# Attention jobs in head pairs: score products back to back, gate weight parts after a pair's bias tiles and exponentials

## The chip, the core and the metric

The kernel runs on one core of one Trainium2 chip. The time is that of one execution on the device in microseconds (us); three runs before the change gave 1437.52, 1441.1 and 1442.85 us, median 1441.1 us. A profiled execution gives a trace of every engine: TensorE (PE, with its weight loads shown apart as PEld), VectorE (DVE), ScalarE (ACT), GpSimd (POOL) and SyncE (SP, which issues most DMAs).

## The reference

One encoder layer on 512 tokens of width 1024, everything in float32: a modulated RMSNorm, then two token mixers whose outputs are gated and projected, then a mixture-of-experts layer of 64 experts, then a last RMSNorm. The change is in the token mixers:

```python
proj = h @ w_in                                   # q, k, v of both mixers, and 2 x 1024 gate columns
o_a = neighbourhood_attention(q, k, v, rpb)       # 8 heads of 64
for g, (window, dilation) in enumerate(((128, 1), (512, 4), (2048, 16))):
    o_g, lse_g = dilated_window_attention(...)    # 4 heads of 64 per group
o_b = sum over g of softmax(lse)_g * o_g
gates = sigmoid(proj[..., dil_end:] + b_gate)
out = (g_a * (o_a @ w_pa) + g_b * (o_b @ w_pb)) @ w_o
```

An attention product is, per head and per tile of 128 queries, q.k over 64 channels, a bias, an exponential with its row sum, a transposition, and the product with v.

## The kernel before

The program writes every engine's instruction order out by hand; semaphores join the engines. It has these stages: modulation from `w_ada`; 30 projection units (q, k, v) of 128 columns each; the attention stage, on which the change bears; output projections; and the expert loop.

**Jobs.** The attention work is a list `JOBS` of 56 jobs. Eight are of kind "group" (dilations 16 and 4, four heads each; one job is a head with its four query tiles, each against one key tile). Sixteen are "band" (dilation 1) and 32 are "na" (neighbourhood): each is one head and one query tile t of four, against the two (t = 0 and 3) or three (t = 1 and 2) neighbouring key tiles. A job is so 512, 256 or 384 score columns wide. Before the change the tiles t = 0 to 3 of one head follow each other, then the next head. An even head has its q and k on partitions 0 to 63 and an odd head on partitions 64 to 127 of the same tiles.

**Stations of a job i.** TensorE: `scores(i)` writes bank `ps_s[i % 2]` (line 1691). VectorE: `biased_scores(i)` adds the bias and takes the row extreme into `sneg[i % 2]` (line 1147). ScalarE: the exponential into `prob[i % 2]` (lines 817 and 824), which first waits until `transposes(i - 2)` has read that buffer. TensorE: `transposes(i)` into `ps_t[i % 2]` (line 1703). VectorE: `transposed_out(i)`, a copy into `pT[i % 2]` (line 1159). TensorE: `values(i)` (line 1718). VectorE, at a head's last tile: `head_out(i)` (lines 1169, 1170 and 1173). `values` of a new head waits (`dve_o`) until the head before the last, which used the same bank, has been taken out.

**Gate products.** Between the jobs TensorE works on 16 gate units of 24 products each (line 1606; three products of rounded high and low parts for each of 8 slices). `filled(i)` says how many of the 384 are due by job i: 3 for each group job, then 7 or 8 for each job, all of them done by the last but one. The weight parts of a unit come by DMA into a ring of three, ScalarE rounds the high part (`hi_part`, line 754), GpSimd subtracts for the low part (`lo_part`, line 622), and ScalarE takes the finished unit out of its bank (`gate_out`, line 802). `gates_by(i)` says which unit's parts are to be ready.

**Bias tiles.** GpSimd writes the bias tiles into a ring of three (lines 647 and 653), one for each na job, one for each band head and each group job.

**What sets the order.** For job i before the change: TensorE goes `scores(i)`, gate products up to `filled(i + 1)`, `transposes(i - 1)`, `values(i - 2)`. VectorE goes `biased_scores(i)`, `transposed_out(i - 1)`, `head_out(i - 2)`, and at seven jobs from job 38 on a piece of `combine`, the merging of the dilated groups. ScalarE makes the high parts ahead of exponential i, GpSimd the low parts ahead of bias tile i.

## Time and profile before

| what | value |
|---|---|
| median of three runs | 1441.1 us (1437.52 to 1442.85) |
| the profiled execution's own time | 1439.01 us |
| its span in the trace | 1437.2 us |
| mean granted TensorE clock | 0.981 of full speed |
| busy TensorE (products) | 1353.8 us, 94% |
| busy VectorE / ScalarE / GpSimd | 40% / 23% / 21% |
| attention stage | 238.1 us (first score product) to 430.0 us (last value product) |

The table reads so: the span is the time from the first to the last traced instruction, the own time adds what lies around it (1.8 us). Busy time is a union of instructions; an engine that is busy all the time can still run slower than it could, because a weight load that nothing covers lies inside the busy time of the product beside it.

### The profile page before, as it was taken

The numbers are of one execution on the slowest core, as the hardware profiler recorded it, in microseconds if no ns is written. First come the engines' busy times: TensorE is split into PE (matmuls) and PEld (weight loads), VectorE is DVE, ScalarE is ACT, GpSimd is POOL, SyncE is SP. The second block draws the span as 40 slices with busy tenths as digits, with TensorE's granted clock in tenths as the row PEclk, the third lists the DMA queues.
The fourth block names the chain that finished last, engine by engine and source line by source line (L and its number), as shares of the span: only waits on it lengthen the run. The fifth ranks groups of instructions, "written<-read, shape, count | busy, mean of one in ns | idle before, by whom it ended". The sixth has DMA issues, their size and how long they took to land.

```text
span 1437.2 us, 15256 instructions
## 1 busy us (share of the span) xinstructions
PE 1353.8 (94%) x4934; PEld 787.6 (55%) x4935; DVE 578.3 (40%) x1445; ACT 334.2 (23%) x740; POOL 297.4 (21%) x257
## 2 busy tenths in 40 slices
PE   1999999999999998899999999999999999999956
PEld 1778787777774455455555555555555555555422
DVE  8446303433443236445333333333333333333227
ACT  3332224433320121122222222222222222222111
POOL 1334433234450000112111111111111111111000
PEclk9899999999999999999999999999999999999988
DMA  9767332122116405378888777777789889888168
GB/s 351 228 216 259 122 91 60 33 87 74 44 39 247 190 30 205 114 275 316 317 325 313 305 305 304 306 297 295 300 327 339 320 322 347 317 330 316 63 228 301
DMA packets 117516, 332.61 MB, mean 231 GB/s; under 512 B 18371, under 2 KB 67042, under 8 KB 88674
## 3 DMA queue, kind: packets, MB, share of 16 engines
q1 hardware_dynamic: 97360, 298.42, 55.2%
q0 software_dynamic: 19008, 33.60, 7.5%
q8 instruction: 25, 0.41, 0.1%
q10 hardware_dynamic: 1106, 0.05, 0.0%
q14 instruction: 17, 0.14, 0.0%
HBM read 327.77 MB, written 39.89 MB: 256 GB/s over the span
## 4 chain that ended last, share of the span: by engine, by line
PE 89%; DVE 4%; DMA 3%; SPq 2%; issue 1%; ACT 1%; POOL 1%; DVEq 0%; POOLq 0%
PE bank L1897 32%; PE bank L1606 17%; PE bank L1917 16%; PE bank L1885 4%; PE bank L1796 4%; PE bank L1691 3%; PE bank L1718 2%; PE bank L1759 2%; DVE arena L1048 2%; PE bank L1807 1%; SPq L590 1%; DMA arena<-pair_dram 1%; PE bank L1703 1%; PE bank L1905 1%; PE bank L1823 1%; PE bank L1762 1%
## 5 line engine op out<-in xcount | busy, mean ns | idle before, releaser
L1897 PE MATMUL bank<-arena 128*128 128x512 f32 x1056 | 463.7, 592 | 1.4 <-DVE arena L1368 1.4
L1897 PEld LDWEIGHTS bank<-arena 128*128 128x128 f32 x1056 | 200.6, 190 | 254.3 <-issue 254.3
L1917 PE MATMUL bank<-arena 128*128 128x512 f32 x528 | 243.7, 604 | 1.8 <-DVE arena L1418 1.8
L882 ACT ACTIVATE arena<-bank,modc,a 128x128 f32<-128x128 f32 x264 | 99.5, 458 | 451.4 <-PE bank L1885 451.4
L685 POOL DMA_INDIRECT arena<-xn_dram,idx_t x66 | 67.1, 1017 | 652.1 <-DVE idx_t L1400 493.3
L622 POOL TENSOR_TENSOR w_lo<-arena,w_hi 128x1024 fp32r<-128x1024 f32 x46 | 117.5, 2555 | 240.0 <-ACT w_hi L754 240.0
L1606 PE MATMUL bank<-h_hi,w_hi 128*128 128x512 f32 x368 | 148.9, 405 | 1.7 <-POOL w_lo L622 1.5
L1917 PEld LDWEIGHTS bank<-arena 128*128 128x128 f32 x528 | 95.5, 191 | 97.5 <-issue 96.1
L1606 PE MATMUL bank<-h_hi,w_lo 128*128 128x512 f32 x368 | 146.3, 398 | 0.0
L1606 PE MATMUL bank<-h_lo,w_hi 128*128 128x512 f32 x368 | 146.1, 397 | 0.0
L1418 DVE COPY arena<-bank 128x256 f32<-128x256 f32 x66 | 28.0, 425 | 292.3 <-PE bank L1905 292.3
L1405 DVE TENSOR_SCALAR arena<-bank,a,modc 128x128 f32<-128x128 f32 x264 | 90.0, 404 | 31.0 <-PE bank L1885 31.0
L693 POOL DMA_INDIRECT pair_dram<-arena,idx_r x66 | 67.6, 1025 | 163.9 <-DVE arena L1426 159.3
L1606 PEld LDWEIGHTS bank<-h_hi,w_hi 128*128 128x128 f32 x368 | 69.6, 189 | 24.4 <-issue 8.2
L1606 PEld LDWEIGHTS bank<-h_hi,w_lo 128*128 128x128 f32 x368 | 69.5, 189 | 21.1 <-issue 7.0
L896 ACT ACTIVATE arena<-bank,info 128x512 f32<-128x512 f32 x66 | 45.4, 688 | 151.7 <-PE bank L1917 151.7
L1606 PEld LDWEIGHTS bank<-h_lo,w_hi 128*128 128x128 f32 x368 | 69.6, 189 | 19.9 <-issue 6.9
L754 ACT CAST w_hi<-arena 128x1024 fp32r<-128x1024 f32 x46 | 48.1, 1045 | 135.9 <-DMA arena<-in_w_in 135.9
L1885 PE MATMUL bank<-ident,arena 128*128 128x128 f32 x528 | 70.7, 277 | 1.8 <-DVE arena L1362 1.8
L1425 DVE TENSOR_SCALAR idx_r<-info 128x1 uint32 (+1 forms) x66 | 10.2, 154 | 141.2 <-PE bank L1917 141.2
L1885 PEld LDWEIGHTS bank<-ident,arena 128*128 128x128 f32 x528 | 65.4, 194 | 2.4 <-DVE arena L1362 1.9
L1082 DVE COPY arena<-bank 128x512 f32<-128x512 f32 x15 | 12.8, 851 | 118.8 <-PE bank L1606 118.8
(270 smaller groups left out, 1317.7 us busy)
## 6 DMA issues: line engine op xcount, KB each, us to landing
arena<-in_we_gate SPq DMA_DIRECT2D x66, 1024.0 KB, 8.5
arena<-in_we_up SPq DMA_DIRECT2D x66, 1024.0 KB, 11.0
arena<-in_we_down SPq DMA_DIRECT2D x66, 1024.0 KB, 5.6
arena<-in_w_ada SPq DMA_DIRECT2D x24, 1024.0 KB, 7.2
arena<-in_w_in SPq DMA_DIRECT2D x46, 512.0 KB, 4.2
arena<-pair_dram SPq DMA_DIRECT2D x4, 2048.0 KB, 17.9
arena<-pair_dram SPq DMA_DIRECT2D x8, 1024.0 KB, 15.6
arena<-in_w_o SPq DMA_DIRECT2D x1, 4096.0 KB, 17.1
```

The lines of the kernel that those rows point to most:

```text
L622: pool.tensor_tensor(lo, full, hi.bitcast(F32), ALU.subtract).then_inc(done, 1)
L685: pool.indirect_dma_start(xg[k], None, xn_dram, bass.IndirectOffsetOnAxis(ap=idx_t[:, k, :], axis=0), bounds_check=last_token, oob_is_err= ...
L693: pool.indirect_dma_start(pair_dram, bass.IndirectOffsetOnAxis(ap=idx_r[:, k, :], axis=0), ysb[k], None, bounds_check=last_pair, oob_is_er ...
L754: act.copy(w_hi[u % WSLOTS], w_full[u % WSLOTS]).then_inc(act_whi, 1)
L882: ins = act.activation(hTs[b][:, k, :], bank[0][:, P * k:P * k + P], ACT.Identity, bias=modc[:, 3, k:k + 1], scale=a2[:, k:k + 1])
L896: act.activation(ysb[k][:, 0:512], bank[4][:, :], ACT.Copy, scale=w).then_inc(act_y, 1)
L1405: ins = dve.tensor_scalar(hTs[b][:, k, :], bank[1][:, P * (k - 4):P * (k - 3)], a2[:, k:k + 1], modc[:, 3, k:k + 1], ALU.mult, ALU.add)
L1606: mm = pe.matmul(ps_proj[u % 2][:, :], w[u % WSLOTS][:, P * k:P * k + P], h[:, k, :], start=(i == 0), stop=(i == 3 * KD - 1))
L1796: mm = pe.matmul(bank[4 + u % 4][:, :], merged[:, k, P * n:P * n + P], wo[:, k, 512 * i:512 * i + 512], start=(k == 0), stop=(k == KD - 1))
L1885: mm = pe.transpose(bank[k // 4][:, P * (k % 4):P * (k % 4) + P], src, ident[:])
L1897: mm = pe.matmul(bank[2 + b][:, :], hTs[b][:, j, :], wgu[k][:, :, j, :], start=(j == 0), stop=(j == KD - 1))
L1917: mm = pe.matmul(bank[4 + i][:, :], aT[k % 2][:, j, :], wd[k][:, j, 512 * i:512 * i + 512], start=(j == 0), stop=(j == 1))
```

## The change

The jobs of band and na are listed in pairs: tile t of an even head, then tile t of the next odd head. The tables that say which head and which bias tile a job uses are derived from the list by key. All engines then go by pairs. TensorE: `scores(i)`, `scores(i + 1)`, gate products up to `filled(i + 1)`, `transposes(i - 2)` and `(i - 1)`, gate products up to `filled(i + 2)`, `values(i - 2)` and `(i - 1)`. VectorE: two biased scores, two copies, two head outputs, at most one combining piece. ScalarE makes the high parts behind the second exponential of a pair, GpSimd the low parts ahead of a pair's two bias tiles and not between them. No instruction is added or taken away.

```diff
@@ -64,23 +64,17 @@
 
 
     out = [("group", g, h, None) for g in (2, 1) for h in range(GH)]
-    out += [("band", 0, h, t) for h in range(GH) for t in range(NT)]
-    out += [("na", 0, h, t) for h in range(NAH) for t in range(NT)]
+    out += [("band", 0, h + o, t) for h in range(0, GH, 2) for t in range(NT) for o in range(2)]
+    out += [("na", 0, h + o, t) for h in range(0, NAH, 2) for t in range(NT) for o in range(2)]
     return out
 
 
 JOBS = jobs()
-HEAD_OF = []
-BIAS_OF = []
-_h = _b = -1
-for _kind, _g, _hh, _t in JOBS:
-    if _t in (None, 0):
-        _h += 1
-    if _kind != "band" or _t == 0:
-        _b += 1
-    HEAD_OF.append(_h)
-    BIAS_OF.append(_b)
-N_HEADS, N_BIAS = _h + 1, _b + 1
+HEADS = list(dict.fromkeys(job[:3] for job in JOBS))
+BIASES = list(dict.fromkeys(job[:3] if job[0] == "band" else job for job in JOBS))
+HEAD_OF = [HEADS.index(job[:3]) for job in JOBS]
+BIAS_OF = [BIASES.index(job[:3] if job[0] == "band" else job) for job in JOBS]
+N_HEADS, N_BIAS = len(HEADS), len(BIASES)
 
 
 def filled(steps):
@@ -631,11 +625,11 @@
 
             pool.wait_ge(pe_col, COLS[2])
             for j, (kind, g, h, t) in enumerate(JOBS):
-                while lo_done < min(gates_by(j), UNITS + GATE_UNITS):
+                while j % 2 == 0 and lo_done < min(gates_by(j - 1), UNITS + GATE_UNITS):
                     lo_part(w_lo[lo_done % WSLOTS], w_full[lo_done % WSLOTS], w_hi[lo_done % WSLOTS], act_whi, lo_done + 1, pool_wlo)
                     lo_done += 1
                 u = BIAS_OF[j]
-                if u == done:
+                if u <= done:
                     continue
                 done = u
                 if u >= 3:
@@ -804,9 +798,6 @@
 
             gate, hi_done = 0, UNITS + 2
             for i, (kind, g, h, t) in enumerate(JOBS):
-                while hi_done < min(gates_by(i), UNITS + GATE_UNITS):
-                    hi_part(hi_done)
-                    hi_done += 1
                 act.wait_ge(dve_ttr, i + 1)
                 if i >= 2:
 
@@ -828,7 +819,10 @@
 
                     act.wait_ge(dve_lse, NG)
                     act.activation(lse[:, 0:3], lse[:, 4:7], ACT.Exp).then_inc(act_lse, 1)
-                while gate < GATE_UNITS - 2 and 3 * KD * (gate + 1) <= filled(i):
+                while i % 2 and hi_done < min(gates_by(i), UNITS + GATE_UNITS):
+                    hi_part(hi_done)
+                    hi_done += 1
+                while i % 2 and gate < GATE_UNITS - 2 and 3 * KD * (gate + 1) <= filled(i):
                     gate_out(gate)
                     gate += 1
             for u in range(hi_done, UNITS + GATE_UNITS):
@@ -1206,14 +1200,17 @@
                         link(ins)
 
             dve.wait_ge(act_bt, 7)
-            for i in range(NJ + 2):
+            for i in range(0, NJ + 4, 2):
                 if i < NJ:
                     biased_scores(i)
-                if 1 <= i <= NJ:
+                    biased_scores(i + 1)
+                if 2 <= i <= NJ:
+                    transposed_out(i - 2)
                     transposed_out(i - 1)
-                if i >= 2:
-                    head_out(i - 2)
-                if COMBINE <= i < COMBINE + 14 and (i - COMBINE) % 2 == 0:
+                if i >= 4:
+                    head_out(i - 4)
+                    head_out(i - 3)
+                if COMBINE <= i < COMBINE + 14:
                     combine((i - COMBINE) // 2)
 
             for k in range(2):
@@ -1723,14 +1720,19 @@
             pe.wait_ge(act_vout, V_UNITS // 2)
             pe.wait_ge(dve_vout, V_UNITS // 2)
             pe.wait_ge(dve_mod, 3)
-            for i in range(NJ + 2):
+            for i in range(0, NJ + 2, 2):
                 if i < NJ:
                     scores(i)
+                    scores(i + 1)
                     gate_products(filled(i + 1))
-                if 1 <= i <= NJ:
+                if i >= 2:
+                    transposes(i - 2)
                     transposes(i - 1)
+                if i < NJ:
+                    gate_products(filled(i + 2))
                 if i >= 2:
                     values(i - 2)
+                    values(i - 1)
             gate_products(3 * KD * GATE_UNITS)
```

TensorE, in the group jobs (before, line 1691 is scores, 1606 gate products, 1703 transposes, 1718 values). A row of scores x4 is a job of four tiles; each float32 product in this list becomes two records in the trace, except transposes:

```order
L1691 MATMUL bank<-arena 128x128 x4
L1606 MATMUL bank<-h_hi,w_hi_54 128x512
L1606 MATMUL bank<-h_lo,w_hi_54 128x512
L1606 MATMUL bank<-h_hi,w_lo_51 128x512
L1703 MATMUL bank<-ident,arena 128x128 x4
L1718 MATMUL bank<-arena 128x64 x4
L1691 MATMUL bank<-arena 128x128 x4
```

The same place after (lines are shifted by three: 1688, 1603, 1700, 1715):

```order
L1688 MATMUL bank<-arena 128x128 x8
L1603 MATMUL bank<-h_hi,w_hi_54 128x512
L1603 MATMUL bank<-h_lo,w_hi_54 128x512
L1603 MATMUL bank<-h_hi,w_lo_51 128x512
L1700 MATMUL bank<-ident,arena 128x128 x8
L1603 MATMUL bank<-h_hi,w_hi_54 128x512
L1603 MATMUL bank<-h_lo,w_hi_54 128x512
L1603 MATMUL bank<-h_hi,w_lo_51 128x512
L1715 MATMUL bank<-arena 128x64 x8
L1688 MATMUL bank<-arena 128x128 x8
```

Scores of two jobs now stand in one row, the gate products between scores and transposes are as many as before, and three more stand between transposes and values; in the band and na jobs the same places hold 7 or 8 gate products each.

VectorE at a change of head in the band jobs, before (line 1147 biased scores with its accumulator read, 1159 the copy of transposed tiles, 1173 the head's output):

```order
L1147 ISA arena<-bank,arena 128x384 [waits act_exp,pool_bias,pe_s]
L1147 ISA arena 128x1
L1159 COPY arena<-bank 128x256 [waits pe_pv,pe_t]
L1173 COPY arena<-bank 128x4x64 [waits pe_pv]
L1147 ISA arena<-bank,arena 128x384 [waits act_exp,pool_bias,pe_s]
L1147 ISA arena 128x1
L1159 COPY arena<-bank 128x384 [waits pe_pv,pe_t]
```

and after (1141, 1153, 1167):

```order
L1141 ISA arena<-bank,arena 128x384 [waits act_exp,pool_bias,pe_s]
L1141 ISA arena 128x1
L1141 ISA arena<-bank,arena 128x384 [waits act_exp,pool_bias,pe_s]
L1141 ISA arena 128x1
L1153 COPY arena<-bank 128x256 [waits pe_pv,pe_t] x2
L1167 COPY arena<-bank 128x4x64 [waits pe_pv] x2
L1141 ISA arena<-bank,arena 128x384 [waits act_exp,pool_bias,pe_s]
```

Both copies now stand behind both biased scores of the next pair, and both head outputs behind both copies.

GpSimd at the first na jobs, before (line 622 low part, 647 bias tile):

```order
L622 TENSOR_TENSOR w_lo_52<-arena,w_hi_55 128x1024
L647 TENSOR_TENSOR arena<-arena,nmask 128x256
L647 TENSOR_TENSOR arena<-arena,nmask 128x384 x2
L622 TENSOR_TENSOR w_lo_53<-arena,w_hi_56 128x1024
L647 TENSOR_TENSOR arena<-arena,nmask 128x256 x2
L647 TENSOR_TENSOR arena<-arena,nmask 128x384
```

and after (616, 641):

```order
L616 TENSOR_TENSOR w_lo_51<-arena,w_hi_54 128x1024
L641 TENSOR_TENSOR arena<-arena,nmask 128x256 x2
L616 TENSOR_TENSOR w_lo_52<-arena,w_hi_55 128x1024
L641 TENSOR_TENSOR arena<-arena,nmask 128x384 x2
L616 TENSOR_TENSOR w_lo_53<-arena,w_hi_56 128x1024
L641 TENSOR_TENSOR arena<-arena,nmask 128x384 x2
```

A low part now always stands ahead of a pair of bias tiles, never between the two.

## Rows read from the trace of the kernel before

**Rows 1.** The page's chain that ended last, shares of the span by engine.

```profile
PE 89%; DVE 4%; DMA 3%; SPq 2%; issue 1%; ACT 1%; POOL 1%; DVEq 0%; POOLq 0%
```

**Rows 2.** Busy time by stretch: PE, PEld, DVE, ACT, POOL, then clock, DMA share, GB/s.

```profile
340.00:360.00 20.00, 20.00 (x100) 14.83 (x98) 6.18 (x20) 5.91 (x15) 9.52 (x9) 1.00 0.18 53
```

**Rows 3.** Waits from 280 to 460 us: who for whom, us, times, longest.

```profile
DVE arena L1147 <- POOL arena L647: 20.1, 9, 3.0
PEld bank L1606 <- issue: 18.6, 42, 0.5
PEld bank L1703 <- ACT arena L824: 0.2, 1, 0.2
```

**Rows 4.** TensorE in order of time, na jobs: start, us, operation, [idle before].

```profile
356.52 0.56 PE L1718 MATMUL bank<-arena 128*128 128x64 f32 x4
357.01 0.70 PE L1691 MATMUL bank<-arena 64*128 64x256 f32 x2
357.63 0.50 PE L1606 MATMUL bank<-h_hi,w_hi 128*128 128x512 f32 x1
357.97 0.39 PE L1606 MATMUL bank<-h_lo,w_hi 128*128 128x512 f32 x1
358.20 0.40 PE L1606 MATMUL bank<-h_hi,w_lo 128*128 128x512 f32 x1
...
363.20 0.38 PE L1703 MATMUL bank<-ident,arena 128*128 128x128 f32 x2
363.42 0.78 PE L1718 MATMUL bank<-arena 128*128 128x64 f32 x6
364.13 0.91 PE L1691 MATMUL bank<-arena 64*128 64x384 f32 x2
364.97 0.50 PE L1606 MATMUL bank<-h_lo,w_hi 128*128 128x512 f32 x1
```

**Rows 5.** TensorE's weight loads at the last of these score products.

```profile
364.12 0.29 PEld L1691 LDWEIGHTS bank<-arena 64*128 64x128 f32 x2
364.96 0.19 PEld L1606 LDWEIGHTS bank<-h_lo,w_hi 128*128 128x128 f32 x1 [0.55 <-issue]
```

**Rows 6.** TensorE, then VectorE, in order of time, group jobs.

```profile
244.53 0.60 PE L1703 MATMUL bank<-ident,arena 128*128 128x128 f32 x4
245.90 1.16 PE L1691 MATMUL bank<-arena 64*128 64x128 f32 x8
246.99 0.50 PE L1606 MATMUL bank<-h_hi,w_hi 128*128 128x512 f32 x1
...
245.17 0.69 DVE L1159 COPY arena<-bank 128x512 f32<-128x512 f32 x1 [0.40 <-PE bank L1703]
246.01 0.42 DVE L1173 COPY arena<-bank 128x256 f32<-128x256 f32 x1
247.09 0.29 DVE L1147 CUSTOM_DVE_ANT_0 arena<-bank,arena 128x128 f32<-128x128 f32 x1 [0.66 <-PE bank L1691]
```

**Rows 7.** All engines in order of time, na jobs.

```profile
422.47 0.38 PE L1703 MATMUL bank<-ident,arena 128*128 128x128 f32 x2
422.89 0.42 DVE L1159 COPY arena<-bank 128x256 f32<-128x256 f32 x1 [1.70 <-PE bank L1703]
423.28 0.18 DVE L1169 RECIPROCAL rz_na<-z_na 128x4 f32<-128x4 f32 x1
```

**Rows 8.** Groups by shape, 262 to 428 us: busy, mean ns, idle before.

```profile
L622 POOL TENSOR_TENSOR w_lo<-arena,w_hi 128x1024 fp32r<-128x1024 f32 x14 | 33.1, 2367 | 94.8 <-ACT w_hi L754 94.8
L647 POOL TENSOR_TENSOR arena<-arena,nmask 128x384 f32<-128x384 f32 x16 | 16.1, 1014 | 2.0 <-DVE nm_na L1147 1.9
L754 ACT CAST w_hi<-arena 128x1024 fp32r<-128x1024 f32 x14 | 14.5, 1033 | 0.0
L1159 DVE COPY arena<-bank 128x384 f32<-128x384 f32 x24 | 13.4, 557 | 29.0 <-PE bank L1703 28.9
L824 ACT ACTIVATE arena<-arena,nm_na 128x384 f32<-128x384 f32 x16 | 9.9, 617 | 43.4 <-DVE nm_na L1147 43.4
```

**Rows 9.** All engines in order of time, the end of the stage.

```profile
428.68 1.34 PE L1718 MATMUL bank<-arena 128*128 128x64 f32 x10
435.17 3.67 PE L1759 MATMUL bank<-arena 128*128 128x512 f32 x8 [1.58 <-DMA arena<-in_w_pb]
```

## The prediction

> **What bounds the kernel now.** I read the page's chain first, then the busy time by stretch, then the waits of the attention stage, then TensorE in order of time. In the chain TensorE holds 89% [rows 1]. In a stretch of the na jobs TensorE is busy for all 20.00 of 20 us at full clock, with VectorE, ScalarE and GpSimd under half [rows 2]. So only what shortens TensorE's own sequence, or makes it wait, moves the time here. VectorE waits 20.1 us for bias tiles [rows 3], but TensorE's transposes wait for ScalarE for only 0.2 us: that wait is paid by nobody, and moving the bias tiles can't win it back. What is left to win lies inside the busy time. The weight loads of gate products stand idle before 42 of them, 18.6 us in all, for "issue" [rows 3], and the example shows where: at 364.12 the loads of a score product, then nothing until the loads of the gate product at 364.96, idle for 0.55 us [rows 5]. Elsewhere the load of the next product runs under the present one; at scores it doesn't.
>
> **The price of one stretch of scores.** Each float32 product is two records. From score start to gate start it is 0.62 us for a 256-column job and 0.84 for a 384-column one [rows 4]: two records of 128 columns more cost 0.22, so 0.11 per record and 128 columns. Six times 0.11 is 0.66, which leaves 0.18 of 0.84 (0.18 of 0.62; and 0.21 of the 1.09 us of a group job, 245.90 to 246.99, which is eight records of 0.11 [rows 6]). I take 0.19. The first gate product behind scores takes 0.34 to the next one (357.63 to 357.97), later ones 0.23: 0.11 more. Ahead of scores, six value records last 0.71 (363.42 to 364.13) and four 0.49, so 0.11 each and 0.05 over. One entry into and exit from scores costs 0.19 + 0.11 + 0.05 = 0.35 us [rows 4].
>
> **Removed: half of these stretches.** 56 stretches of scores become 28. If nothing is paid between the two jobs of a pair, 28 x 0.35 = 9.8 us go. From the other side, if the 0.19 (drain and uncovered load) remains because the second job sits on the other 64 partitions, 28 x 0.16 = 4.5 us go. I take the upper value: inside a group job, four products follow each other at 0.11 per record with nothing uncovered [rows 6]. The extra gate stretch, now entered from transposes and left to values, is priced by its neighbours: transposes start 0.23 after the last gate product (the normal pitch), and two of them last 0.22 up to values at 363.42 [rows 4], which leaves nothing over. It costs 0.
>
> **Possible: the two jobs overlap.** The scores use 64 of 128 partitions (the "64*128" in the row [rows 4]), the even head one half of TensorE's rows and the odd head the other. The order is a, b of the even job and a', b' of the odd one. b can't stream before a, nor b' before a'. If a' may stream beside b, one record of each pair is hidden: 12 pairs of 384 columns x 0.33, 12 of 256 x 0.22, 4 group pairs x 0.11 = 7.0 us. No row of before shows two products side by side, so the ends are 0 and, if both jobs ran wholly side by side, 12 x 0.66 + 12 x 0.44 + 4 x 0.88 = 16.7 us. I take 7.0, because the order of starts allows just that one, and because the gap at [rows 5] shows that TensorE treats the 64-partition products as another arrangement of its array than the 128-partition ones.
>
> The Trainium skill (TensorE: Matmul & The Clock Gate, "Part 3: Packing small matmuls", and its closing table) says that products on different row groups run at the same time, started about 4 ns apart, yet that matmuls start and end strictly in program order. The trace of before shows neither. By the first rule the term of 7.0 us stands, and by the second it can't be the full 16.7; without the first the sum is that of the second case below. The skill (TensorEngine Tiling (Array Packing), "Key Properties") adds that a change of tiling mode drains TensorE and a change of tile alone does not, which is the upper value of the term before; the gap of [rows 5] agrees with the first half of it.
>
> **Added: TensorE's waits.** Values now follow their own transposes in the same round, so VectorE's copies, and at a new head a head output, must fit under the second gate stretch. I count from the first transpose of a pair.
>
> - Group jobs: the first copy starts at 0.64 (244.53 to 245.17), two copies of 0.69 (0.62 apart) end at 1.95, the head output of 0.42 at 2.33 [rows 6]. TensorE is at values after two transposes of 0.44 and three gate products of 0.23: 1.57. It waits 0.76. This holds for two rounds (values of jobs 2 and 4; in the round of job 6 eight gate products cover it): 1.5 us.
> - na jobs at a new head: first copy at 0.42 (422.47 to 422.89), both done at 1.2, reciprocal (0.22 to the next) and a multiply of the size of the 0.42 row: 1.85 for the even head [rows 6, 7]. TensorE comes at 0.44 + 7 x 0.23 = 2.05. No wait, with 0.2 to spare. In other rounds the margin is larger.
> - Gate weight parts, now behind both exponentials. Exponential i waits for the transpose of i - 2 (0.42), two exponentials take 0.71 each (617 ns, read of the sum), the high part 1.03, the low part 2.37: ready at 5.2 [rows 8]. TensorE needs them, at the tightest (gate unit 10, one product into the round of job 36), after 0.44 + 8 x 0.23 + 0.93 of values + 1.53 of scores + 0.34 = 5.1 us, or 4.8 with overlap. Unit 3 is about as tight. Both: 0.3 us, or 0.9 with overlap. The other units start three or more products later and are covered.
> - Low part ahead of a pair's two bias tiles at a new head (rounds of jobs 26, 42 and 50): with the shorter exponentials of 256-column jobs (0.60 each) the low part is done at 5.0, bias tiles 2 x 1.01 = 7.0, biased scores 0.65, two copies 0.8, head output 0.64: 9.1, against TensorE at values at 8.7 (8.4 with overlap) [rows 8]: 3 x 0.4 = 1.2, or 3 x 0.7 = 2.1 with overlap.
> - The end: the last round has no second gate stretch. Values of job 52 come 0.66 after the transpose and wait until 0.53 + 0.56 = 1.1 for the copy, and the last pair's values wait about 0.4 for theirs; before, TensorE also lost about 0.4 there. Net 0.45. The head outputs behind it are covered by the w_pb transfer, for which TensorE stood idle 1.58 us anyway [rows 9].
>
> Together 3.5 us, or 5.0 with overlap. From below the waits are bounded by 0 (all covered); from above by 28 rounds of 0.76, the longest wait that I found: 21 us, which only the slower case below comes near. VectorE's combining pieces stand last in a round and end before the next transposes, and SP's waits (values of job 23, eight head outputs) are met long before the unit behind them is due. Both cost 0.
>
> **The sum.** Against the profiled execution: 1439.0 - 9.8 - 7.0 + 5.0 = 1427.2 us. That execution lay 2.1 us under the median of the three runs; on the median's scale, 1441.1 - 11.8 = 1429.3, rounded to **1429**.
>
> **The rivals.**
>
> 1. No overlap: b', a' and the rest go one after the other. 1441.1 - 9.8 + 3.5 = 1434.8 us. For it: nothing in the trace shows products side by side. Against: the separate halves.
> 2. No gain: no overlap, and the 0.19 stays between the halves. 1441.1 - 4.5 + 3.5 = 1440.1 us. For it: the uncovered load stands at each switch into 64-partition work. Against: it stands at no product within a group job.
> 3. Slower: GpSimd becomes the bound of a round. Low part, two bias tiles, biased scores and copies stand in one line in the 14 rounds that carry a unit's parts; the line ends 8.1 us after the first transpose (first copy) and values are wanted at 8.7, a margin of 0.6. Were the line 2 us longer in each (a low part or a transfer delayed), TensorE would wait 14 x 1.4 = 19.6 us: 1441.1 - 11.8 + 19.6 = 1449 us. It decides from a delay of 0.6 us on. Against: the low part's mean is 2367 ns with GpSimd's idle time of 94.8 us before it [rows 8], so it has time, and nothing there is slow by contention now.
>
> **How the numbers follow.** Overlap 0.46, no overlap 0.33, no gain 0.12, slower 0.09. The measurement tells about 0.5% (7.2 us) from no change. The overlap case is faster but for its tail, a third of the no-overlap case too: 0.54 faster. Slower is the last case: 0.09. The rest is 0.37. The range holds the first two cases and reaches to the third: 1424 to 1441; the likeliest case alone has 1425 to 1434 (waits of 1 to 9 us). Full overlap (1422) and the slower case are left out.
>
> **What would show it.** In the new trace: 28 stretches of scores with one idle gap of the weight loads each; within a pair the odd job's first record starting with the even job's second (overlap) or 0.33 us behind it (none); the stretch of a 384-column pair 1.2 or 1.5 us long; values of jobs 2 and 4 waiting 0.8 us for a head output; no wait of transposes; the stage 12 us shorter and all behind it unchanged. Wrong would be a VectorE or GpSimd releaser at many values or gate products, or scores of a pair as far apart as before.

## The result

The changed kernel took 1425.1 us (median of 6 runs, 1420.3 to 1428.0) against 1439.0 us for the kernel before in the same comparison, 13.9 us less. The ratio on record is 0.9873, with a 95% interval of 0.9846 to 0.9901. It is not the quotient of the two medians, which is 0.990; on the 1441.1 us of before it gives 1422.8 us, 18.3 us less. In the repetition (b0 below) the medians are 1421.5 and 1440.6 us, 19.1 us apart, and the ratio is 0.9874. So the gain is between 14 and 19 us. 1429 was forecast, a gain of 11.8 us, with a range from 1424 to 1441. The direction was right. By the ratio the gain was half as large again as forecast, and the time fell 1.2 us below the range; the median of 1425.1 us by itself lies inside it. The traces below don't depend on this: they show one term of the sum at twice its size.

| | before | changed, 1st profile | changed, 2nd profile |
|---|---|---|---|
| own time of the profiled execution | 1439.0 | 1424.7 | 1422.2 |
| span | 1437.2 | 1422.9 | 1420.4 |
| attention stage, first score to last value product | 191.9 | 179.4 | 177.0 |
| of it group part, up to the first band scores | 24.1 | 26.5 | 24.0 |
| of it the rest, 24 rounds of band and na pairs | 167.9 | 153.0 | 153.0 |

The second profile is that of a repetition, below. Of the 14.3 us between the first two spans, 12.5 lie in the stage. 1.5 lie ahead of it, in code that the change leaves alone: the granted clock from 150 to 200 us was 0.97 in before and 1.00 in both profiles of the changed kernel. That part isn't the change's.

The page of the changed kernel, its span and TensorE's busy time, with the waits of TensorE from 236 to 440 us:

```profile
span 1422.9 us, 15256 instructions
PE 1335.5 (94%) x4934; PEld 780.8 (55%) x4935; DVE 572.2 (40%) x1445; ACT 332.1 (23%) x740; POOL 298.9 (21%) x257
...
PEld bank L1603 <- issue: 11.0, 26, 0.5
PEld bank L1715 <- DVE arena L1153: 6.4, 10, 1.1
PE bank L1603 <- POOL w_lo L616: 1.2, 3, 0.6
PE bank L1715 <- DVE arena L1167: 1.0, 2, 0.7
PE bank L1715 <- DVE arena L1164: 0.9, 2, 0.6
```

As many instructions, 18 us less busy time of TensorE. The idle gaps of the weight loads of gate products for "issue" fell to 26 and 11.0 us over the whole stage. In before they were 47 and 20.7 us over the whole stage (the 42 and 18.6 of [rows 3] begin at 280 us). In their place stand new waits, for VectorE's copies and head outputs and for GpSimd's low part.

TensorE in the changed kernel, a round of na pairs of 384 columns, in order of time (start, us), as [rows 4] for before:

```profile
350.13 0.61 PE L1715 MATMUL bank<-arena 128*128 128x64 f32 x4
350.67 0.92 PE L1688 MATMUL bank<-arena 64*128 64x384 f32 x4
351.52 0.50 PE L1603 MATMUL bank<-h_hi,w_lo 128*128 128x512 f32 x1
352.65 0.50 PE L1603 MATMUL bank<-h_hi,w_hi 128*128 128x512 f32 x1 [0.64 <-POOL w_lo L616]
```

The scores of two jobs, four records, last 0.85 us from 350.67 to 351.52. One job alone, two records, lasted 0.84 in before [rows 4]. The second job adds 0.01 us. The number of starts up to a given time shows how; this is line 1688 of the changed kernel up to 351.0 and up to 351.2 us (count, duration in ns, first and last start):

```profile
L1688 PE MATMUL bank<-arena x2: 587/587/587, 350.7 to 350.7; 64*128 64x384 f32 x2
L1688 PE MATMUL bank<-arena x4: 482/535/587, 350.7 to 351.1; 64*128 64x384 f32 x4
```

Two records start together at 350.7 and two at 351.1. In before, one started at 364.1 and one at 364.6. The program issues both records of the even job ahead of the odd one's, so the even job's second record has not started when a record of the odd job has: each half kept only its own order here. Which records start together can be told from the signals: the last record of each job raises the semaphore `pe_s`, and in all 24 band and na pairs of this trace neither of the first two records does and both of the last two do. The two at 350.7 are so the first records of both jobs, 7 ns apart.

### The profile page after: what moved, and what is told of

Same layout as the page of the kernel before. It is cut to its first block, busy times and chain, and to the rows that moved or that the text cites. A ratio compares the mean times of both kernels' runs of the same rounds, so it can differ in the third digit from the quotient of the medians.

```text
span 1422.9 us, 15256 instructions
## 1 busy us (share of the span) xinstructions
PE 1335.5 (94%) x4934; PEld 780.8 (55%) x4935; DVE 572.2 (40%) x1445; ACT 332.1 (23%) x740; POOL 298.9 (21%) x257
## 4 chain that ended last, share of the span: by engine, by line
PE 69%; DVE 3%; DMA 2%; POOL 1%; ACT 1%; issue 1%; SPq 0%; DVEq 0%; POOLq 0%; ACTq 0%
PE bank L1899 32%; PE bank L1919 16%; PE bank L1887 4%; PE bank L1798 4%; PE bank L1603 2%; PE bank L1761 2%; DMA arena<-pair_dram 2%; PE bank L1809 1%; PE bank L1715 1%; PE bank L1907 1%; PE bank L1825 1%; PE bank L1764 1%; POOL w_lo L616 1%; PE bank L1999 1%; PE bank L1788 1%
## 5 line engine op out<-in xcount | busy, mean ns | idle before, releaser
L616 POOL TENSOR_TENSOR w_lo<-arena,w_hi 128x1024 fp32r<-128x1024 f32 x46 | 120.8, 2628 | 224.9 <-ACT w_hi L748 224.9
L1603 PEld LDWEIGHTS bank<-h_hi,w_hi 128*128 128x128 f32 x368 | 70.1, 190 | 22.9 <-POOL w_lo L616 5.2
L890 ACT ACTIVATE arena<-bank,info 128x512 f32<-128x512 f32 x66 | 45.4, 688 | 151.7 <-PE bank L1919 151.7
L1422 DVE TENSOR_SCALAR idx_r<-info 128x1 uint32 (+1 forms) x66 | 10.2, 154 | 141.3 <-PE bank L1919 141.3
L1141 DVE CUSTOM_DVE_ANT_0 arena<-bank,arena 128x128 f32<-128x128 f32 (+2 forms) x80 | 29.7, 408 | 81.7 <-PE bank L1688 41.0
```

The costliest lines, as they stand in the source:

```text
L616: pool.tensor_tensor(lo, full, hi.bitcast(F32), ALU.subtract).then_inc(done, 1)
L890: act.activation(ysb[k][:, 0:512], bank[4][:, :], ACT.Copy, scale=w).then_inc(act_y, 1)
L1603: mm = pe.matmul(ps_proj[u % 2][:, :], w[u % WSLOTS][:, P * k:P * k + P], h[:, k, :], start=(i == 0), stop=(i == 3 * KD - 1))
```

## Experiments

Kernels with the same letter ran on one chip together with the kernel before. "Group" and "rest" are the two parts of the stage in the profile of each. Both are compared with care. Group parts have a spell of halved clock in all but b1, c1 and d3, and four have a second one. The rest is at full clock but in a4, b2 and b3, where the clock was at half for 6.8, 3.4 and 6.8 us of it. Only the intervals of c1 and c3 reach a difference of 2% from before, and those of neighbouring kernels overlap, so small differences between kernels are read from the stage, not from the medians.

| kernel | median us | ratio to before | interval | group | rest |
|---|---|---|---|---|---|
| changed | 1425.1 | 0.9873 | 0.9846 to 0.9901 | 26.5 | 153.0 |
| a1 both heads in one half | 1433.4 | 0.9935 | 0.9911 to 0.9958 | 29.4 | 161.8 |
| a2 head outputs first | 1420.7 | 0.9850 | 0.9809 to 0.9891 | 22.2 | 151.7 |
| a3 group scores in turn, gates moved | 1420.0 | 0.9844 | 0.9804 to 0.9885 | 22.8 | 153.0 |
| a4 8 gate products per group job | 1428.4 | 0.9893 | 0.9851 to 0.9935 | 33.6 | 151.5 |
| b0 changed again | 1421.5 | 0.9874 | 0.9841 to 0.9907 | 24.0 | 153.0 |
| b1 a2 and a3 | 1417.1 | 0.9846 | 0.9813 to 0.9878 | 20.3 | 151.8 |
| b2 b1, parts earlier | 1420.5 | 0.9853 | 0.9822 to 0.9884 | 21.2 | 153.9 |
| b3 parts earlier alone | 1427.1 | 0.9897 | 0.9861 to 0.9934 | 25.0 | 156.6 |
| c1 b1, bias tiles first | 1414.2 | 0.9821 | 0.9781 to 0.9860 | 20.3 | 150.4 |
| c2 c1, parts earlier | 1417.0 | 0.9847 | 0.9806 to 0.9887 | 20.9 | 148.6 |
| c3 bias tiles first alone | 1418.5 | 0.9842 | 0.9799 to 0.9884 | 26.5 | 150.4 |
| c4 scores apart | 1450.3 | 1.0059 | 1.0031 to 1.0088 | 34.4 | 171.2 |
| d1 group scores in turn alone | 1423.3 | 0.9879 | 0.9849 to 0.9909 | 22.9 | 153.0 |
| d2 group gates moved alone | 1421.5 | 0.9873 | 0.9848 to 0.9899 | 25.2 | 153.0 |
| d3 a2, c3 and d1 | 1415.8 | 0.9836 | 0.9803 to 0.9869 | 20.2 | 150.4 |

**Theory and rival.** The gain has two parts: half as many entries into and exits from scores, and two heads at once on the two halves of TensorE. The rival: one of the two alone.

### Both heads in one half (a1)

```diff
-    out += [("na", 0, h + o, t) for h in range(0, NAH, 2) for t in range(NT) for o in range(2)]
+    out += [("na", 0, h + o, t) for h in (0, 1, 4, 5) for t in range(NT) for o in (0, 2)]
```

(and likewise for the band and group jobs.)

> The changed kernel, but the two heads of a pair are both even or both odd (0 with 2, 1 with 3), so that both jobs' scores use the same half of TensorE. Order and waits are the changed kernel's. If the gain came mainly from the two halves working at the same time (12 pairs x 0.66 us, 12 x 0.44 us, and some 0.3 us for each of 4 group pairs, 14.4 us): 12 to 15 us slower than the changed kernel, near 1438 us, and a 384-column pair of score products 1.5 us long instead of 0.85. If it came from the halved number of score stretches alone: within 3 us of the changed kernel, 1425 us.

TensorE in this kernel, a 384-column pair:

```profile
351.98 1.55 PE L1688 MATMUL bank<-arena 64*128 64x384 f32 x4
353.47 0.50 PE L1603 MATMUL bank<-h_hi,w_lo 128*128 128x512 f32 x1
```

1.49 us against 0.85, as the overlap theory has it; 1.06 against 0.63 for 256 columns. Twelve pairs of each make 0.64 x 12 + 0.43 x 12 = 12.8 us. The group pairs take 1.98 at full clock against 1.64: 4 x 0.34 = 1.4 more. Both parts of the gain are real: this kernel is still faster than the one before. But it is only 8.8 us slower than the changed one in the rest of the stage and about 8 to 9 us in the medians, not 12 to 15. The difference stands in the waits: TensorE's visible idle time in the rest is 0.6 us here and 3.4 in the changed kernel (b0). That is 2.8 of the 4 us that are missing: a longer stretch of scores covers what a shorter one lays bare.

### Scores apart (c4)

```diff
                     scores(i)
-                    scores(i + 1)
                     gate_products(filled(i + 1))
+                    scores(i + 1)
```

> The changed kernel with the first gate stretch of a round between the two jobs' scores instead of behind them, so that scores stand in 56 stretches again and no two heads' scores side by side; pairs, the second gate stretch, and all other engines as in the changed kernel. Overlap and the halved number of stretches are both undone: 24 rounds x 0.89 us = 21 us, less up to 5 us of waits that the longer round covers, so the rest of the stage is 170 us (153.0 in the changed kernel, 167.9 in the one before) and the kernel 15 to 18 us slower than the changed one, slightly over the one before. With both heads in one half the rest was 161.8 us, so 8 us of it would be the price of stretches, the remainder overlap. If pairing gains in another way (fewer waits or better overlapped engines): well under 165 us.

The rest is 171.2 us, as expected, and the kernel is slower than before. From here to a1 is the price of 24 stretches: 171.2 - 161.8 = 9.4 us, 0.39 each, where 0.35 was worked out. TensorE's visible idle time in the rest is 1.8 us here and 0.6 in a1; without that difference it is 0.34 each. And pairing with the scores apart costs 171.2 - 167.9 = 3.3 us over the kernel before, of which 1.7 us are visible waits and 0.4 the transposes of job 6, which now lie in the rest. The whole of the gain comes from putting the scores side by side. (The times of this kernel also hold a group part of 34 us, at half clock for 20.5 us of it, so its 25 us to the changed kernel are more than the 18 of the rest, and more than the 15 to 18 that were expected.)

### The changed kernel again (b0)

> The changed kernel as it is, a second profile and more times, on the chip of the three other kernels of this call. If the spell of low clock in the group jobs (granted clock 0.50 from 256 to 260 us) belongs to this order of work, it is there again, at the same jobs, and the group part of the stage (first score product to the first band score product) is 26.5 us long. If it is chance of one execution, the group part is 22 to 24 us.

Busy time and granted clock from 254 to 262 us (the last three columns are clock, DMA share and GB/s), of the first profile and then of this one:

```profile
254.00:262.00 8.00, 8.00 (x38) 6.67 (x38) 3.91 (x20) 2.94 (x15) 1.17 (x1) 0.57 0.00 0
```

```profile
254.00:262.00 8.00, 7.32 (x53) 6.01 (x52) 4.51 (x24) 3.19 (x16) 1.17 (x1) 1.00 0.23 66
```

The same program, 38 products in 8 us at a mean of 0.57 and 53 at 1.00. So this spell comes and goes between executions and cost the first profile 26.5 - 24.0 = 2.5 us. What tips it is open, see below. Both profiles have a shorter spell at the first scores (b0: 3.4 us at half clock, so 1.7 us lost by estimate), which before doesn't have. At full clock two waits of values in the group jobs stand out, 0.68 us each; this is the first, with the round that follows:

```profile
251.55 1.97 PE L1715 MATMUL bank<-arena 128*128 128x64 f32 x16 [0.68 <-DVE arena L1167]
253.44 1.71 PE L1688 MATMUL bank<-arena 64*128 64x128 f32 x16
```

### Head outputs ahead of the biased scores (a2)

```diff
+                if i >= 4:
+                    head_out(i - 4)
+                    head_out(i - 3)
                 if i < NJ:
                     biased_scores(i)
```

> The changed kernel, with VectorE's head outputs ahead of the biased scores instead of behind the copies. If values at a new head wait for the head output behind the copies: the wait of 0.67 us at 252 us in the trace is gone, and those at 3 to 5 other new heads; 2 to 3 us faster. If the granted clock of 0.56 from 254 to 262 us came from that idle stretch, it stays at 1.00 there and the kernel gains 4 us more, 1419 us in all. If the low clock comes from something else in the group jobs, it stays low and the gain is 2 us.

The waits of values for head outputs are gone, and a full-clock group round takes 5.83 us instead of 6.74. The second spell of low clock was not there in this profile; but b0 shows that it may be absent anyway, so this profile alone shows nothing on its cause. What replaces them in the na jobs is a wait for VectorE's copy (0.40 and 0.42 us), since these sit behind biased scores that wait for a bias tile. The rest fell by 1.3 us.

### More gate products in the group jobs (a4)

```diff
-FILL_GROUP = 3
+FILL_GROUP = 8
```

> The changed kernel, with 8 gate products for each group job instead of 3, and 6.8 instead of 7.7 for each later job. If the second gate stretch covers VectorE's copies and head output: no wait of values in the group jobs (1.6 us less), and with more 128-row products there the clock stays at full (4 to 5 us less), but the later rounds have 0.9 x 0.23 x 2 = 0.4 us less cover each, and lose up to 0.2 us in each of 24 rounds. Net 2 to 5 us faster. If the low clock is not due to waits or to the mix of products: no faster than 1425 us.

It missed: the stage is 5.7 us longer than in the first profile of the changed kernel. 40 products more in the group jobs are 9.3 us there and the same less later, so the rest should be 143.7 us; it is 151.5. Of these 7.8 us, 4.2 are additional visible waits, since later rounds lost their cover, and 3.4 by estimate are a spell of half clock from 281.2 to 288.0 us. One wait alone, at the change from group to band and just ahead of that spell, is 2.49 us:

```profile
280.75 1.58 PE L1715 MATMUL bank<-arena 128*128 128x64 f32 x8 [2.49 <-DVE arena L1167]
```

### Group scores in turn (a3, d1, d2)

In the group jobs the overlap was 0.34 us of the 0.88 that a full one would give.

```diff
+            def pair_scores(i):
+                for q_tile in range(NT):
+                    for j in (i, i + 1):
+                        q, k, p0, _ = heads(*JOBS[j][:3])
+                        cut = slice(P * q_tile, P * q_tile + P)
+                        mm = pe.matmul(ps_s[j % 2][:, cut], q[p0:p0 + HD, cut], k[p0:p0 + HD, cut], start=True, stop=True)
```

> The changed kernel, with the four products of the even and of the odd group job of a pair issued in turn (even tile 0, odd tile 0, even tile 1, ...). In the changed kernel these 16 records take 1.64 us, where the 384-column jobs overlap wholly. If the halves overlap only where products of both stand near each other in the order: about 1.1 us a pair, 4 x 0.5 = 2 us less, partly eaten by the waits of values for VectorE. If the group records are bound by their weight loads (0.09 to 0.1 us each): 1.6 us a pair as before and no change.

Contrary to what was written there, this kernel also had the first gate stretch of the four group rounds behind their transposes; the next two runs take the two apart.

> The changed kernel with the group scores of a pair issued in turn and nothing else moved (the earlier run with them in turn had also put the first gate stretch of the group rounds behind the transposes). If the place in the order bounds the overlap: 16 records of scores in 1.1 us instead of 1.64, the wait of values for the head output unchanged at 0.7 us since it is counted from the transposes, group part at full clock 22 us instead of 24.0. If the move of the gate stretch gave the gain: 24 us.

> The changed kernel with all six gate products of a group round behind the transposes and the scores as they were. Values wait no longer for the copies (0.69 us more cover) but transposes come right behind scores. If the turn of the scores gave the gain of the earlier run: 16 records in 1.6 us, group part 23.3 to 24 us. If the move gave it: 22 us.

TensorE in d1, one group round, in order of time:

```profile
248.75 1.16 PE L1699 MATMUL bank<-arena 64*128 64x128 f32 x16
250.66 1.03 PE L1712 MATMUL bank<-ident,arena 128*128 128x128 f32 x8
253.40 1.97 PE L1727 MATMUL bank<-arena 128*128 128x64 f32 x16 [1.01 <-DVE arena L1167]
255.30 1.16 PE L1699 MATMUL bank<-arena 64*128 64x128 f32 x16
```

The 16 records are 1.16 us busy against 1.71 in b0: the turn alone does it, and d2, with the move alone, has 1.71. So the overlap is not bound by weight loads; products of the two halves overlap only when they stand near each other in the order. Two records of one half ahead are near enough for full overlap, eight are not. In b0's group rounds the odd job's first record starts right behind the even job's fifth, with three of the even job's not started yet, and three records of 0.11 us are the 0.34 us that are hidden. But the round is 6.55 us long (248.75 to 255.30) against 6.74 in b0 (246.70 to 253.44): of 0.55 us, 0.33 came back as a longer wait for the head output, 1.01 instead of 0.68. The expectation that this wait would not change was wrong: VectorE's line starts at the scores with eight biased pieces, not at the transposes. A full-clock round is 6.55 us long in d2 and in a3 too, so the move alone gains as much as the turn alone, and both together gain no more: in a3 the wait is 1.07 us. The group part of d2, 25.2 us, is longer than was expected for either case, with 6.8 us of half clock in it. The times of d1 and d2 can't be told from b0's.

### Gate weight parts two jobs earlier (b3, b2), bias tiles first (c3, c1, c2)

```diff
-            return UNITS + filled(step + 3) // (3 * KD) + 1
+            return UNITS + filled(step + 5) // (3 * KD) + 1
```

> The changed kernel, with only the parts made two jobs earlier. If parts that come late cost it 3 us in the band and na jobs: rest of the stage 150 us instead of 153. If not: 153 us as before.

> As the last, and the gate weight parts of a unit are made two jobs earlier on ScalarE and GpSimd. If the waits for the low part (0.31, 0.21 and 0.64 us) and the late bias tiles behind it, which hold back VectorE's copies and so the values at new heads (0.36, 0.34, 0.61 us), come from parts that are due too late behind the exponentials: all six waits go, the rest of the stage falls from 153 to 149 or 150 us, 3 us less than the kernel before it in this list. If the transfers can't come earlier (the ring of three): ScalarE waits for them, exponentials are late, no gain or up to 3 us slower.

> Both edits together: group scores of a pair issued in turn, and head outputs ahead of the biased scores. If their gains are separate (0.5 us for each of 4 group pairs; waits of 1 us behind the interleaved scores gone): the group part is 20 us long against 22.2 and 22.8 with one edit each, and the kernel is 6 to 8 us faster than the changed one. If VectorE's copies become what values wait for: the group part stays at 22 us and the gain at 5 us.

b1 met its first expectation in the group part, 20.3 us, and has no half clock in it, where a2 and a3 have 3.4 us. Its full-clock round is 5.56 us long against 5.83 in a2, 6.55 in a3 and 6.74 in b0: head outputs first bring most of it alone. Its median is 4.4 us under b0's; the intervals overlap. b2 and b3 missed. In b3 no wait for a low part is left, yet the rest is 3.6 us longer. Values now wait at new heads for up to 1.8 us, and behind the longest of these waits the clock fell to half (TensorE in order of time, then the stretch with its clock as in b0):

```profile
270.54 2.45 PE L1715 MATMUL bank<-arena 128*128 128x64 f32 x16 [1.81 <-DVE arena L1167]
```

```profile
271.80:278.60 6.80, 6.80 (x23) 4.82 (x23) 1.32 (x5) 0.22 (x1) 0.00 (x0) 0.50 0.00 0
```

6.8 us at half clock cost 3.4 us by estimate, so at full clock the rest would be near the 153.0 us of b0: the low-part waits that went and the longer waits at new heads about cancel. b2 has 3.4 us of half clock behind a wait of 1.72 us; without it its rest would be 152.2 us against b1's 151.8. So the edit does not help by itself, and what it costs through waits is small; the 3.6 us, which the text for c2 takes for the price of the edit, are mostly clock. All engines of b0 around such a wait show the queue that forms (GpSimd, VectorE, TensorE):

```profile
392.49 2.36 POOL L616 TENSOR_TENSOR w_lo<-arena,w_hi 128x1024 fp32r<-128x1024 f32 x1 [2.67 <-ACT w_hi L748]
394.81 4.34 POOL L641 TENSOR_TENSOR arena<-arena,nmask 128x384 f32<-128x384 f32 x5
396.00 0.56 DVE L1141 CUSTOM_DVE_ANT_0 arena<-bank,arena 128x384 f32<-128x384 f32 x1 [3.80 <-POOL arena L641]
397.29 0.75 DVE L1153 COPY arena<-bank 128x256 f32<-128x256 f32 x2
397.96 0.17 DVE L1163 RECIPROCAL rz_na<-z_na 128x4 f32<-128x4 f32 x1
398.16 0.42 DVE L1164 TENSOR_TENSOR arena<-bank,rz_na 128x256 f32<-128x256 f32 x1
398.73 1.17 PE L1715 MATMUL bank<-arena 128*128 128x64 f32 x8 [0.62 <-DVE arena L1164]
```

The low part ends, two bias tiles follow, VectorE has waited 3.80 us for the first, and the copies, which have been ready, and the head output stand behind it. But GpSimd idled 2.67 us ahead of the low part, and a tile, in its ring of three, needs only the biased scores of three jobs before. So the first of these lines, which stood ahead of bias tile j, became the second, behind bias tile j:

```diff
-                while j % 2 == 0 and lo_done < min(gates_by(j - 1), UNITS + GATE_UNITS):
+                while j % 2 and lo_done < min(gates_by(j - 2), UNITS + GATE_UNITS):
```

> The changed kernel with only the bias tiles ahead of the low part. Rest of the stage 153.0 us before; values at new heads wait 0.40, 0.33 and 0.62 us there behind late bias tiles. If the tiles cause these: 151.5 us or less, the three waits gone. If the head outputs alone cause them: 153 us.

> Interleaved group scores and head outputs first (as in the run with both), and on GpSimd a pair's two bias tiles stand ahead of the low part that is due at the same place, instead of behind it. The tiles need only biased scores of two jobs before, so they can be written while GpSimd now idles for the high part. If bias tiles that are late behind a low part hold back VectorE's copies: the waits of values (0.40, 0.42 us) go, VectorE's 3 to 4 us of idle time behind a bias tile go, those for the low part (0.31, 0.21, 0.64) stay; the rest of the stage is 150.5 us instead of 151.8, the kernel 1 to 2 us faster than with both. If the tiles delay the low part: its waits grow to 2 us, no gain.

> As the last, with the gate weight parts made two jobs earlier. By itself that edit made the rest of the stage 3.6 us longer. If it did so because a bias tile stood behind a low part that waited for its transfer: with the tiles ahead it costs nothing now and takes the waits for the low part (1.2 us) away, rest of the stage 149 to 150 us. If it did so through ScalarE, which waits for the transfer ahead of exponentials: 153 us or more again.

The rest fell to 150.4 us in both c3 and c1. In c3 the three waits for a head output in the rest are gone; in c1 VectorE's waits for bias tiles have no row left, and the three waits for the low part, as long as before, are what remains besides the end. The waits from 264 us on (who for whom, us in total, times, longest), one row of b0 and one of c1:

```profile
DVE arena L1141 <- POOL arena L641: 27.9, 7, 4.8
```

```profile
PE bank L1602 <- POOL w_lo L616: 1.2, 3, 0.6
```

With the tiles first, parts two jobs earlier (c2) take these away too: rest 148.6 us, a gain of 1.8 us, where the same edit without them (b3, b2) gained nothing even with the half clock taken off. c2 differs from b2 in the tiles alone, and by that count its rest is 3.6 us shorter (152.2 to 148.6). So it was the late bias tiles that ate the gain of the earlier parts. In the medians c2 is not faster than c1; they overlap.

> Group scores in turn, head outputs first, bias tiles first, with the gate stretches where the changed kernel has them. If these three edits carry the gain of the fastest run so far (stage 170.7 us with all gate products of the group rounds behind the transposes): stage 169.5 to 171 us, within 2 us of it, at least 5 us faster than the changed kernel.

The stage is 170.6 us, as expected. c1 at 1414.2 us (0.9821) has the lowest median, d3 at 1415.8 us (0.9836) the same within the intervals. By the ratios both are some 6 to 8 us under the changed kernel, with intervals that overlap its own; the stage, 170.6 and 170.7 against 177.0 us in b0, shows the gain, of which 1.7 us is b0's half clock at the first scores.

## Why the prediction was right or wrong

- **What bounds the kernel: right.** VectorE's waits for bias tiles were paid by nobody in before, and the gain came from within TensorE's busy time.
- **Price of a stretch, 0.35 us: right.** 0.39 by c4 against a1, 0.34 without the waits. Nothing is paid between the two jobs, as taken: no gap of the weight loads lies within a stretch of the changed kernel.
- **Extra gate stretch at 0: right.** Transposes of four tiles now last 0.35 to the gate product and that takes 0.31 to the next (b0, the rounds of 256 columns), 0.66 in all, where 4 x 0.11 + 0.23 gives 0.67.
- **Overlap, 7.0 us: the step that failed.** The prediction took one hidden record a pair, "because the order of starts allows just that one". The runs show two records of each band and na pair hidden, 12.8 us by the stretches of a1 against those of the changed kernel, and 1.35 in the group pairs: 14.1 us, twice the term. The upper end that the prediction named for it, 16.7, was nearer. The changed kernel's trace has starts at 350.7, 350.7, 351.1 and 351.1 for an order of even, even, odd, odd, and the odd job's first record is one of the first two. The Trainium skill (TensorE: Matmul & The Clock Gate, "Part 3: Packing small matmuls") says that matmuls start and end strictly in program order, and the prediction used that to exclude full overlap. For these products on two halves the measurement differs, and it decides. The same section says that products on different row groups run at the same time, and this trace agrees, with 7 ns between the two starts.
- **Waits, 5.0 us: right in place, too small in cost.** b0 has 4.7 us of visible idle time in the stage, at the places named: values of jobs 2 and 4 (0.68 each, 0.76 worked out), gate units 3 and 10 (0.31 and 0.64, 0.9 in all), head outputs at jobs 26, 42 and 50 (0.40, 0.33, 0.62), the end (0.62). Missed were unit 5 (0.21) and a copy wait of 0.24. But a wait costs more than the idle time that the trace shows: in c3 1.6 us of it went and the rest became 2.6 us shorter. The whole account for b0 is 9.8 + 14.1 = 23.9 us taken out and 14.9 gained in the stage, so 9.0 came back. In the rest it is 24 x 0.35 + 12.8 = 21.2 us against 15.3 (14.9, and 0.4 for the transposes of job 6, which now lie in it): 5.9 came back, 3.4 of it visible. In the group part 2.8 us were taken out and 0.4 moved into the rest, and its length went only from 24.1 to 24.0: 3.1 came back, 1.4 visible and 1.7 by estimate from the clock.
- **Clock: not foreseen.** Full clock was assumed throughout, as in before. In the group jobs of the changed kernel the clock was at half for 3.4 us in b0 and for 10.2 us in the first profile, which by estimate is 1.7 and up to 5.1 us of the gain.
- **Rival 3, GpSimd's line: the mechanism is real, the price wasn't reached.** At new heads the late bias tiles cost values 0.33 to 0.62 us each of visible waiting, and c3 takes these waits away by moving the tiles alone. In b3 such waits grew to 1.6 and 1.8 us.

So the second term was 7.1 us too small, and 4.0 us more than the 5.0 forecast came back through waits and clock; the two errors partly cancel, and the stage gained 14.9 us at nearly full clock where 11.8 was the sum. That the total came near is in part luck. The range stopped at 1424 because full overlap was left out of it. The 1422 us given there for full overlap don't follow from the prediction's own terms either: 1441.1 - 9.8 - 16.7 + 5.0 is 1419.6.

## What to carry to other kernels

Where a product uses half of TensorE's partitions, issue the other half's next to it in the order, product for product where there are many (in d1 that took 0.55 us off a stretch of 16 records, though most of it came back as a wait); look at the gap of the weight loads at such products to see what each entry costs. Then walk each other engine's queue again: when TensorE's round gets shorter, small things that stood behind one another without harm (a bias tile behind a weight part, a head output behind copies) become its waits, and reordering those and the group scores took another 6.4 us off the stage (177.0 to 170.6 us), 1.7 of it clock, beside the 14.9 of the change.

## What the runs showed of the hardware

- Products on the two halves of the partitions ran wholly side by side although the order had two of one half first: 4 records of 384 columns in 0.85 us. With eight of one half first, only 0.34 of 0.88 us was hidden: the first record of the other half started behind the fifth of the eight. With one product of each half in turn, 16 records took 1.09 us instead of 1.64.
- The granted clock fell to 0.50, the lower of its two levels, for some microseconds at places in the stage, and TensorE was busy while it was low. It fell at the first scores in both profiles of the changed kernel (mean 0.65 from 238 to 242 us) and not in before, b1, b3, c1 or d3, although all have the same 0.83 us of idle time ahead of these scores. It fell again later in the stage of the first profile, a1, a4, b2, b3 (twice), c3 and c4, and not in the others.
- Each of these eight later falls began 0.4 to 2.9 us behind the end of a wait of TensorE of 0.67 us or more: 0.67 in the first profile, a1 and b3, 0.68 in c3, 0.93 in c4, 1.72 in b2, 1.81 in b3, 2.49 in a4. No such fall stands in a2, b1, c1, c2, d2 and d3, whose TensorE never waits as long in the stage. But two waits of 0.68 in b0, of 1.01 and 1.03 in d1 and of 1.07 in a3, and single ones of 1.47 in b2, 1.60 in b3 and 0.83, 1.09 and 1.30 in a4, had no fall behind them. So such a wait stood ahead of every later fall and didn't decide it. No experiment varied the wait alone, and the cause stays open.
